# Two-layer mixture-of-experts backbone: filler rows left out of the indirect transfers, and routing work of the first expert product in another order

**Trace summary.** One profiled execution on the slowest core, in us unless ns is written; L12 is line 12 of the kernel. 1 busy time (PEld: TensorE's weight loads), 2 busy tenths in 40 slices (PEclk: granted clock), 3 DMA queues, 4 the chain that ended last, 5 costly groups with the idle time before them and its releaser, 6 DMA issues.

```text
span 1210.2 us, 12002 instructions
## 1 busy us (share of the span) xinstructions
PE 1017.3 (84%) x4600; PEld 486.8 (40%) x4600; DVE 382.3 (32%) x841; ACT 270.4 (22%) x488; POOL 167.5 (14%) x161
## 2 busy tenths in 40 slices
PE   5799989999799997887828999997786978877783
PEld 3244436443544343333315546444564433332333
DVE  2189898212441111101114103427215111100113
ACT  3304555316101010000115002224431000000003
POOL 2006890000211111111100000000002111001000
PEclk9799999999699999989968999999896999888896
DMA  9984635817799999999865223001133999999953
GB/s 323 389 307 164 238 121 214 306 69 315 253 341 386 380 384 384 405 391 406 339 228 203 70 69 139 34 37 70 70 139 131 367 392 393 411 395 401 412 251 113
DMA packets 64517, 315.82 MB, mean 261 GB/s; under 512 B 4538, under 2 KB 4883, under 8 KB 52162
## 3 DMA queue, kind: packets, MB, share of 16 engines
q1 hardware_dynamic: 56192, 290.47, 62.6%
q0 software_dynamic: 6752, 20.05, 4.9%
q10 hardware_dynamic: 1506, 4.38, 0.9%
HBM read 301.33 MB, written 13.55 MB: 260 GB/s over the span
## 4 chain that ended last, share of the span: by engine, by line
PE 51%; DMA 24%; issue 7%; POOL 7%; DVE 5%; ACT 4%; SPq 2%; POOLq 0%; PEldq 0%; DVEq 0%; ACTq 0%
DMA ring<-in_moe_w_up 16%; PE ps L768 13%; PE ps L983 7%; POOL V L567 6%; PE ps L979 5%; PE ps L956 5%; DMA H<-in_moe_w_up 4%; PE ps L667 3%; PE ps L784 3%; PE ps L1040 3%; PE ps L680 2%; DVE ps L1683 2%; DMA ring<-in_ada_w 2%; SPq L483 2%; PE ps L697 1%
## 5 line engine op out<-in xcount | busy, mean ns | idle before, releaser
L768 PE MATMUL ps<-ring,UB 128*64 128x512 f32 (+1 forms) x1136 | 273.2, 561 | 51.4 <-DMA ring<-in_moe_w_up 32.4
L768 PEld LDWEIGHTS ps<-ring,UB 128*64 128x64 f32 (+1 forms) x1136 | 92.3, 136 | 177.7 <-issue 168.9
L1564 DVE COPY V<-ps 128x384 f32<-128x384 f32 (+1 forms) x32 | 15.7, 491 | 393.8 <-PE ps L667 393.8
L575 POOL DMA_INDIRECT UB<-token_rows,idx x32 | 29.5, 923 | 711.2 <-DVE idx L1474 309.9
L1683 DVE SCALAR_TENSOR_TENSOR ps<-UB,cw,ps 128x512 f32<-128x512 f32 (+1 forms) x174 | 117.0, 710 | 3.3
L919 PE MATMUL ps<-H,ring 128*128 128x512 f32 x256 | 113.5, 602 | 1.8 <-ACT H L1126 1.8
L1160 ACT ACTIVATE V<-ps 64x512 f32<-64x512 f32 (+1 forms) x46 | 24.1, 525 | 352.9 <-PE ps L768 352.8
L784 PE MATMUL ps<-ring,V 128*64 128x512 f32 (+1 forms) x544 | 97.0, 535 | 2.5 <-issue 2.0
L983 PE MATMUL ps<-H,ring 128*128 128x256 f32 (+1 forms) x256 | 88.7, 500 | 6.4 <-ACT H L1126 5.4
L567 POOL TENSOR_TENSOR V<-V,zrow 128x512 f32<-128x512 f32 x60 | 76.4, 1273 | 100.2 <-ACT zrow L1221 91.7
L768 PE MATMUL ps<-W,UB 128*64 128x512 f32 (+1 forms) x160 | 67.7, 603 | 15.5 <-DMA ring<-in_moe_w_up 14.4
(11 more groups left out here) (229 smaller groups left out, 1071.4 us busy)
## 6 DMA issues: line engine op xcount, KB each, us to landing
ring<-in_moe_w_up SPq DMA_DIRECT2D x25, 2048.0 KB, 24.4
ring<-in_moe_w_down SPq DMA_DIRECT2D x24, 2048.0 KB, 29.6
ring<-in_moe_w_gate SPq DMA_DIRECT2D x24, 2048.0 KB, 28.6
ring<-in_ada_w SPq DMA_DIRECT2D x20, 2048.0 KB, 15.9
ring<-in_conv_pw_w SPq DMA_DIRECT2D x6, 2048.0 KB, 19.1
ring<-in_diff_w_qkv SPq DMA_DIRECT2D x6, 2048.0 KB, 17.1
W<-in_moe_w_gate SPq DMA_DIRECT2D x5, 2048.0 KB, 30.9
W<-in_ada_w SPq DMA_DIRECT2D x4, 2048.0 KB, 7.9
```

The costliest lines, as they stand in the source:

```text
L768: mm = pe.matmul(dst, hT[:, b, k * P:(k + 1) * P][:, half_rows(h)], w[:, k, c * n:(c + 1) * n], start=(k == 0), stop=(k == KC - 1))
```

**Starting point.**

| what | value |
|---|---|
| time, median of 3 runs | 1214.58 us |
| the profiled execution | 1211.93 us, span 1210.2 us |
| TensorE busy | 1017.3 us (84%) |
| VectorE / ScalarE / GpSimd busy | 382.3 / 270.4 / 167.5 us |
| DMA traffic | 315.82 MB, mean 261 GB/s |
| weights' queue (q1) | 290.47 MB, 62.6% of 16 engines' span |
| gathers from token_rows (L575) | x32, 923 ns of GpSimd each |
| scatters to expert_rows (L599) | x39, 990 ns of GpSimd each |

**Computes.**

```python
def _moe(h, router_w, router_b, w_gate, w_up, w_down):
    scores = jax.nn.sigmoid((h @ router_w).astype(jnp.float32))
    ...                       # best group of 4 experts, then top 2 experts inside it
    gates = jnp.sum(jax.nn.one_hot(idx, N_EXPERTS) * wts[..., None], axis=1)
    for e in range(N_EXPERTS):
        a = jax.nn.silu(h @ w_gate[e]) * (h @ w_up[e])
        out = out + gates[:, e:e + 1] * (a @ w_down[e])
    return out

def reference(...):
    for i in range(DEPTH):                                       # 2 layers
        m_lat = split(silu_c @ ada_w[i] + ada_b[i], 6)           # m_ctx alike
        h = modulate(rms_norm(x), m[0], m[1])
        x = x + m[2] * mixer(h)                                  # conv, then attention
        h2 = modulate(rms_norm(x), m[3], m[4])
        x = x + m[5] * _moe(h2)      # 512 tokens in layer 0, the 256 latent ones in layer 1
    return _rms_norm(lat, final_norm_g)
```

**Patch.** Four things are changed. The gathers and scatters get a bound, and filler places get an index beyond it (the lists' constants are shifted by 4096, and the shift is added back to the product), so that they are left out by the transfer. The second scatter of layer 0 is issued for every expert without a branch. In layer 0 the products of the three modulation pieces stand ahead of the rank sums, their copy no longer waits for the stores of the rows, and the wait that held the sixth expert piece is gone. Lists 1 and 2 are computed behind the first gate/up product, and the gathers of experts 2 and 3 are issued ahead of the wait for them.

```diff
@@ constants @@
-        c[:, C_TOK + t] = t * P + i
+        c[:, C_TOK + t] = t * P + i - FAR
...
-            c[:, C_DST + k * NT + t] = to
+            c[:, C_DST + k * NT + t] = to - FAR
...
+        c[:, C_WROW + h] = (2 + 2 * h) * FAR + i // (MH, MQ)[h]
@@ tiles @@
-        adaR = [zrow[:, 0:512], R[:, :], V[:, 3 * D + FE:4 * D]]
-        picks = [zrow[:, :], UB[:, 3 * D:4 * D], UB[:, 2 * D:3 * D]]
+        adaR = [zrow[:, 0:512], R[:, :], sg[:, 1, :]]
+        picks = [zrow[:, :], zrow[:, :], UB[:, 3 * D:4 * D]]
...
-        Ys = nc.dram_tensor("expert_rows", (2 * NTOK + 2 * P + 2, D), F32, kind="Internal").ap()
+        Ys = nc.dram_tensor("expert_rows", (2 * NTOK, D), F32, kind="Internal").ap()
@@ SyncE @@
-                    if l == 0 and n == HELD:
-                        for s in m.h_in:
-                            sp.wait_ge(s, 16)
@@ GpSimd @@
                     pool.indirect_dma_start(
                         hrow[0:M, e % 2, :], None, Hs[:, :],
-                        bass.IndirectOffsetOnAxis(ap=idx[0:M, e:e + 1].bitcast(U32), axis=0)).then_inc(m.h_in[e % 2], 16)
+                        bass.IndirectOffsetOnAxis(ap=idx[0:M, e:e + 1].bitcast(U32), axis=0),
+                        bounds_check=NTOK - 1, oob_is_err=False).then_inc(m.h_in[e % 2], 16)
...
+                load_rows(2)
+                load_rows(3)
                 pool.wait_ge(m.wrow_r, l + 1)
-                pool.wait_ge(m.num_r, l + 1)
...
-                    half(0)
-                    if NH == 2:
-                        n = pool.value_load(numI[0:1, e:e + 1], min_val=0, max_val=2 * NTOK)
-                        with pool.If(n > MH):
-                            half(1)
...
+                    for h in range(NH):
+                        pool.indirect_dma_start(Yparts[h], bass.IndirectOffsetOnAxis(ap=wrow[:, e, h:h + 1].bitcast(U32), axis=0),
+                                                y_part(e % 2, h), None, bounds_check=2 * NTOK * (2 + 2 * h) - 1,
+                                                oob_is_err=False).then_inc(m.y_out[e % 2], 16)
@@ TensorE @@
+                if l == 0:
+                    for g in range(21, 24):
+                        ada_rows(g)
                 pe.wait_ge(m.pair_r, l + 1)
...
+                row_list(0)
                 if l == 0:
-                    for g in range(21, 24):
-                        ada_rows(g)
                     ada_turn(2)
-                    pe.wait_ge(ada_c, 3)
...
                 rows(0)
+                if l == 0:
+                    pe.wait_ge(ada_c, 3)
                 gate_up(0)
+                for i in range(1, 1 + NH):
+                    row_list(i)
                 rows(1)
@@ ScalarE @@
                 if l == 0:
-                    act.wait_ge(m.hs_w, 16 * sum(TL[0:l + 1]))
                     ada_rows_copy(2)
@@ VectorE @@
                 v.wait_ge(m.list_p, 1)
-                v.tensor_copy(idx[:, :], list_out(0)).then_inc(m.idx_r, 1)
+                v.tensor_scalar(idx[:, :], list_out(0), float(FAR), None, ALU.add).then_inc(m.idx_r, 1)
+                if l == 0:
+                    take_mods(2)
...
                 for h in range(1, NH):
                     v.nop().then_inc(m.y_c[h], 1)
+                for h in range(NH):
+                    v.wait_ge(m.list_p, h + 2)
+                    i = v.tensor_scalar(wrow[:, :, h], list_out(h + 1), 2.0 + 2.0 * h, C(C_WROW + h, 1), ALU.mult, ALU.add)
+                i.then_inc(m.wrow_r, 1)
                 rows(1)
```

More of the change, by code:

```diff
@@ L69 @@
 C_WROW = C_SEL + QW
-C_WPAD = C_WROW + 4
-C_IOTA = C_WPAD + 2 * E
+C_IOTA = C_WROW + 2
 C_TOK = C_IOTA + P
@@ L74 @@
 REC = 8
+FAR = 4096
 C_REC = C_DST + 2 * NT
@@ L107 @@
 SPARE = [(4, 5, 0), (4, 5, 2)]
-HELD = RING - 1
 MIX_BLOCKS = (2, 4)
@@ L255, in build @@
         ps = ctx.enter_context(nc.psum_tensor("ps", [P, 8, 512], F32))
-        ov = sg[:, :, :].rearrange("p a b -> p (a b)")[:, 0:4 * OVER * E].rearrange("p (a b) -> p a b", a=4)
+        ov = sg[:, :, :].rearrange("p a b -> p (a b)")[:, 0:3 * OVER * E].rearrange("p (a b) -> p a b", a=3)
         tap_rows = H[:, 0:2, :].rearrange("p j t -> p (j t)")
@@ L591, in experts @@
                     pool.nop().then_inc(m.y_free, 1)
+                load_rows(2)
+                load_rows(3)
                 pool.wait_ge(m.wrow_r, l + 1)
-                pool.wait_ge(m.num_r, l + 1)
                 Yparts = [Ys[:, :].rearrange("r (c n) -> (r c) n", c=P // n) for n in (MH, MQ)]
                 def write(e):
-                    def half(h):
-                        pool.indirect_dma_start(Yparts[h], bass.IndirectOffsetOnAxis(ap=wrow[:, e, h:h + 1].bitcast(U32), axis=0),
-                                                y_part(e % 2, h), None).then_inc(m.y_out[e % 2], 16)
                     for s in m.y_c:
                         pool.wait_ge(s, e + 2)
-                    half(0)
-                    if NH == 2:
-                        n = pool.value_load(numI[0:1, e:e + 1], min_val=0, max_val=2 * NTOK)
-                        with pool.If(n > MH):
-                            half(1)
-                        with pool.Else():
-                            at = 2 * NTOK + 2 * P + e % 2
-                            pool.dma_start(Ys[at:at + 1, 0:QW], zrow[0:1, 0:QW]).then_inc(m.y_out[e % 2], 16)
+                    for h in range(NH):
+                        pool.indirect_dma_start(Yparts[h], bass.IndirectOffsetOnAxis(ap=wrow[:, e, h:h + 1].bitcast(U32), axis=0),
+                                                y_part(e % 2, h), None, bounds_check=2 * NTOK * (2 + 2 * h) - 1,
+                                                oob_is_err=False).then_inc(m.y_out[e % 2], 16)
                 def written(e):
@@ L617, in written @@
                     pool.nop().then_inc(m.y_free, 1)
-                load_rows(2)
-                load_rows(3)
                 for e in range(E):
@@ L736, in experts, with row_list @@
                 pe.wait_ge(m.rows_c, 2 * T)
-                for i in range(1 + NH):
+                def row_list(i):
                     pe.wait_ge(m.pick_r, i + 1)
@@ L830, in experts @@
                 pe.wait_ge(m.num_r, l + 1)
-                pe.wait_ge(m.rows_c, 2 * T)
                 rows(0)
+                if l == 0:
+                    pe.wait_ge(ada_c, 3)
                 gate_up(0)
+                for i in range(1, 1 + NH):
+                    row_list(i)
                 rows(1)
@@ L1462, in experts, with spread @@
                 link(v.tensor_reduce(rank.rearrange("p (k t) -> p k t", k=2), mine, AX.X, ALU.add))
-                for i, (r0, n) in enumerate(((0, P), (0, MH), (MH, MQ))[0:1 + NH]):
+                def spread(i):
+                    r0, n = ((0, P), (0, MH), (MH, MQ))[i]
                     shape = [P, 2 * T, P // n, n]
@@ L1468, in experts @@
                                     ALU.is_equal).then_inc(m.pick_r, 1)
[L1469 to L1472, removed]
+                spread(0)
+                off, num = ints[:, 0, 0:E], ints[:, 1, 0:E]
+                link(v.tensor_reduce(num, sums(0).rearrange("p t e -> p e t"), AX.X, ALU.add))
+                v.tensor_copy(numI[:, :], num).then_inc(m.num_r, 1)
                 v.wait_ge(m.list_p, 1)
-                v.tensor_copy(idx[:, :], list_out(0)).then_inc(m.idx_r, 1)
-                place = ov[:, :, :].rearrange("p a b -> p (a b)")
-                have, at = place[:, 2 * T * E:2 * T * E + 2 * E], place[:, 2 * T * E + 2 * E:2 * T * E + 4 * E]
+                v.tensor_scalar(idx[:, :], list_out(0), float(FAR), None, ALU.add).then_inc(m.idx_r, 1)
+                if l == 0:
+                    take_mods(2)
                 for h in range(NH):
[L1479 to L1489, removed]
+                    spread(1 + h)
                 link(v.tensor_reduce(off, sums(1).rearrange("p t e -> p e t"), AX.X, ALU.add))
@@ L1509, in rows @@
                     c.then_inc(m.h_c, 1)
-                if l == 0:
-                    take_mods(2)
                 rows(0)
```

**Effect.** Faster: a run takes 0.77% less time than it did.

The changed kernel takes 1205.93 us (median of 13 runs, 1200.06 to 1211.53) against 1215.98 us (13 runs, 1209.54 to 1218.19): ratio 0.9923, 95% interval 0.9905 to 0.9941. It is faster by about 10 us, where 20 us were forecast. The profiled execution took 1200.06 us with a span of 1198.3 us, against 1211.93 and 1210.2 us.

The account below looks back on a forecast made before the run. The prediction took the weights' stream to bound most of both expert stages. From 1214.6 us it took 17 us for filler rows and 3 us for layer 0's start, about 1194.5 us, with 1184 to 1207 us holding 8 in 10.

Parts of the forecast that it names:

- The limit: In most of both expert stages, the weights' stream sets the time: DMA engines full (share 0.99 and 1.01), TensorE has gaps.
- Filler rows: Gathers and scatters of both expert layers: skipping fillers frees about 11 us in layer 1, 9 in layer 0; 17 counted.
- The start of layer 0: Before layer 0's first product: lists and modulation pieces leave its way, product 3 to 6 us earlier, net gain 3 us.
- The other side: Skipped rows still cost engines time; layer 0's stores and gather land 10 us later: about 1222 us; chance of slower 0.03.
- The sum: Whole kernel: 1214.6 us less 17 for filler rows and 3 for the start of layer 0, about 1194.5 us.

**Why the prediction was wrong.**

**Main cause.** The change makes the kernel 10 us faster and not 20, because it lets three more 2 MB weight pieces into the DMA engines while the token rows of layer 0 are being stored. The last store then lands after 27.9 us instead of 14.0, the first gather waits for it (335.6 us against 320.0), the first expert product starts at 342.7 us against 335.5, and the weights' stream, with all eight slots full, stands meanwhile. With the hold on the weights put back (the sixth expert piece waits for the first two gathers), and nothing else changed, the last store landed after 13.4 us, the first product started at 329.2 us, and the kernel took 1194.25 us (ratio 0.9816) where the change as made took 1205.93 us (0.9923): that one wait is worth about 12 us.

**The limit: right for layer 1, half right for layer 0.** The prediction took the weights' stream as the limit in most of both expert stages. In layer 1 the engines are full (share 1.01 from 960 to 1120 us), and with only the filler rows skipped the stage got shorter by 11.1 us for 10.1 us of engine time freed. In layer 0 the engines are full from 360 us on (share 1.01 from 360 to 424 us), but there TensorE is busy too, 63.28 of 64 us. From the first product on, the chain that ended last runs through TensorE until 423.8 us before and until 479.9 us after. The stretch from 424 to 600 us, in which TensorE has gaps, was taken as the whole stage.

**Filler rows: right in the engines' time, probably too much for layer 0.** It counted 11 us freed in layer 1, 9 us in layer 0, and 17 us of them in the end. The row queue gave up 10.1 us in layer 1 (8.4% of 260 us to 4.5%) and 8.3 us in layer 0. With only the fillers skipped, the kernel took 1199.02 us, ratio 0.9849, about 18 us less than before in the same session; by the interval it is 12 to 25 us, so the size of the whole term was right as far as this can tell. In that kernel's profile, an execution that is only 11.2 us shorter than the one before, layer 1 gained 11.1 us but layer 0 only 3.8, with TensorE ahead of the first wait for weights until 469.8 us instead of 423.8. That TensorE's limit ate the rest of layer 0's part is the reading of the chain, and was not tried by itself.

**The start of layer 0: the step that failed.** The prediction said that the first product would start 3 to 6 us earlier, since two lists and the modulation pieces leave its way, with a net gain of 3 us. It knew that the gather waits for the stores and that unheld weights share the engines with them, and put no number on that. The product started 7.2 us later, 5.5 us of it counted from the first store. TensorE had done its routing work by 319.4 us and then waited 20.57 us for the gather: the 14.8 us of work taken off its way (7.0 of lists, 7.8 of modulation pieces) gained nothing, since another wait ended last. With the hold kept and fillers skipped, the same reordering starts the first product at 329.22 us against 338.08 without the reordering, and layer 0 takes 300.8 us against 307.6. The kernel takes 1194.25 us against 1199.02, which fits the forecast gain of 3 us, though the intervals of the two ratios (0.9782 to 0.9851, 0.9799 to 0.9900) overlap.

**The other side.** The strongest counter named two things together: skipped rows that still cost the engines their time, and stores and first gather 10 us late, for 1222 us. The second came true (the gather was 15.6 us late), the first did not. With the new order and the early weights but the fillers still moved, the kernel took 1221.96 us, ratio 1.0049. The counter held the right mechanism, and it was left out of the sum.

**The sum.** Forecast: 17 us for fillers and 3 us for the start. Measured: about 18 us for fillers alone, and for the rest of the change about 8 us the other way (10 us below the kernel before, where skipping alone was 18 us below it). The time lies inside the range of 1184 to 1207 us, at its edge; the gain is half of the forecast one. The forecast of 1194.5 us is what the kernel takes with the hold kept (1194.25 us); that it agrees so closely is luck, since the filler term is measured to within some 6 us only and layer 0's part of it seems not to have come in full.

**What to carry to other kernels.**

Before letting bulk loads start earlier, look for small transfers that are issued in the same microseconds and that the next stage waits for; the weights that came early here filled the last free slots, nothing could follow them, and the kernel lost 12 us by them. When work is taken off one engine's way, find the wait that ends second and price the change by that one. Filler rows in indirect transfers are real traffic: in layer 1, where the engines were full, skipping them was worth their share of the queue; in layer 0, where TensorE was the limit for part of the stage, it seems to have been worth less.

**What the runs showed of the hardware.**

Between the first store at 305.4 us and the last landing at 334.7 us the queues of the kernel after moved this (packets, MB, share of 16 engines; q1 brings weights, q10 holds the four stores):

```profile
q1 hardware_dynamic: 616, 8.78, 73.5%
q10 hardware_dynamic: 576, 2.10, 17.6%
```

With the hold put back, from the first store at 305.4 us to the last landing at 320.2 us, they moved this:

```profile
q1 hardware_dynamic: 187, 2.54, 50.7%
q10 hardware_dynamic: 576, 2.10, 34.8%
```

The stores are the same 576 packets and take about the same engine time, 5.2 us of all sixteen. What differs is the weights beside them: 616 packets of 14.3 KB against 187. In the kernel after, the two queues moved nearly the same number of packets, but a packet of weights is four times as large as one of the stores (3.6 KB), so the stores had 19% of the bytes and landed about when the weights' queue had drained: the engines' share falls from 1.01 from 320 to 330 us to 0.43 from 330 to 340 us.

The Trainium skill, page "DMA: Bandwidth & Descriptors", section "Queues, rings and completion order", says that each engine takes turns between its queues, a packet at a time. By that rule, if the packets that the profile counts are the ones it means, an estimate of the stores' share from these packet sizes is 3.6 / (3.6 + 14.3), or 20%, and 2.1 MB would take some 28 us at the 372 GB/s measured over this stretch; the trace has 27.9 us and 19%. The trace agrees with the rule; other sizes of packets were not tried.

Rows beyond the bound keep their packet and lose their bytes. With only the fillers skipped the row queue has 6752 packets, as many as before, and 12.86 MB instead of 20.05; the kernel has 1742 more packets of under 512 B (6280 against 4538), for 1760 filler rows (1024 in layer 1, 736 in layer 0). They cost the engines next to nothing: 36% of the bytes went, and the queue's engine time fell by a third, from 4.9% to 3.3% of the span. GpSimd's own time for a gather rose from 923 to 977 ns in that kernel, and to 981 ns in the kernel after.
